# The first two grams of a gated linear recurrence, made as column sums of elementwise products

### What is the reference?

```python
def gla_chunk_scan(q, k, log_f, v):
    """S_t = diag(f_t) S_{t-1} + k_t v_t^T, o_t = S_t^T q_t; chunkwise, q, k, log_f, v: (B, S, H, d), float32"""
    ...
        b = jnp.cumsum(lfx, axis=2)
        rel = b[:, :, :, None, :] - b[:, :, None, :, :]
        decay = jnp.exp(jnp.where(causal, rel, -jnp.inf))
        scores = jnp.einsum('bhtk,bhsk,bhtsk->bhts', qx, kx, decay)
        o = (jnp.einsum('bhts,bhsv->bhtv', scores, vx)
             + jnp.einsum('bhtk,bhkv->bhtv', qx * jnp.exp(b), state))
    ...

def hgrn2_bidirectional(q, f_fwd, f_bwd, inp, gate, lb, norm_gain):
    ...
    o_f = gla_chunk_scan(qh, k_f, lf_f, vh)
    o_b = flip(gla_chunk_scan(flip(qh), flip(k_b), flip(lf_b), flip(vh)))
    o = o_f + o_b
    ...
```

### What was edited?

The gram of level -1 is used on its diagonal alone, and that of level 0 on pairs of neighbours. Both are now sums over channels of an elementwise product of keys and queries. VectorE makes the product (128 x 512), ScalarE copies it to a rounded high part, VectorE takes the rest, and TensorE multiplies a 128 x 128 matrix of ones with both. Every row of the result holds the sums; level -1 is multiplied by the identity when it is kept, and level 0 goes through its mask as before.

```diff
+        products_hi = nc.alloc_sbuf_tensor_at("products_hi", [P, 512], F32R, offset=wide_place + 4 * 512)[:, :]
+        products_lo = nc.alloc_sbuf_tensor_at("products_lo", [P, 512], F32R, offset=wide_place + 4 * 1544)[:, :]
+        ones = sb("ones", [P, P], F32R)
...
+                def products_high(u, l):
+                    act.wait_ge(S.paired, 2 * u + l + 2)
+                    if u or l == 0:
+                        act.wait_ge(S.grams, (LEVELS + 1) * u + 1 if l == 0 else (LEVELS + 1) * (u - 1) + 2)
+                    act.activation(products_hi, EQ[:, 1] if l < 0 else EQ[:, 3], ACT.Copy).then_inc(S.pair_hi, 1)
...
                             if d == 5:
+                                products_high(u, -1)
                                 act.wait_ge(S.rec_prep, 2 * u + 2)
...
-                                act.wait_ge(S.mixed, (LEVELS + 1) * u + l + 1)
+                                if u or l:
+                                    act.wait_ge(S.mixed, LEVELS * u + l)
                                 act.activation(crossed(EQ[:, 0], 0, L, l), crossed(PI, 0, 512 + L, l),
                                                ACT.Exp).then_inc(S.decays, 1)
+                                if l == 0:
+                                    products_high(u, 0)
...
+                def products_low(u, l):
+                    products = EQ[:, 1] if l < 0 else EQ[:, 3]
+                    dve.wait_ge(S.pair_hi, 2 * u + l + 2)
+                    dve.tensor_tensor(products_lo, products, products_hi.bitcast(F32), ALU.subtract).then_inc(S.pair_lo, 1)
...
-                                dve.tensor_tensor(keys(-1), EQ[:, 0], EQ[:, 1], ALU.add).then_inc(S.mixed, 1)
+                                link(dve.tensor_tensor(keys(-1), EQ[:, 0], EQ[:, 1], ALU.add))
+                                dve.tensor_tensor(keys(-1), keys(-1), q, ALU.mult).then_inc(S.paired, 1)
+                            if d == 5:
+                                products_low(u, -1)
...
-                                    ins = dve.tensor_copy(S_diag, src)
+                                    ins = dve.tensor_tensor(S_diag, ident[:, None, :].broadcast_to([P, 4, P]), src, ALU.mult)
...
                                 dve.tensor_tensor(EQ[:, 3], q, EQ[:, 0], ALU.mult).then_inc(S.mixed, 1)
+                                if l == 0:
+                                    dve.wait_ge(S.mixed, LEVELS * u + 1)
+                                    dve.tensor_tensor(crossed(EQ[:, 3], 0, 1, 0), crossed(EQ[:, 3], 0, 1, 0),
+                                                      crossed(keys(0), 1, -1, 0), ALU.mult).then_inc(S.paired, 1)
...
+                        for u in range(4):
+                            if s == REC[u] + FIRST_LEVEL:
+                                products_low(u, 0)
...
-                        pe.wait_ge(S.mixed, n + 1)
...
+                        if l <= 0:
+                            pe.wait_ge(S.pair_hi, 2 * u + l + 2)
+                            mm(dst, ones[:, :], products_hi, stop=False)
+                            pe.wait_ge(S.pair_lo, 2 * u + l + 2)
+                            mm(dst, ones[:, :], products_lo, start=False).then_inc(S.grams, 1)
+                            continue
+                        pe.wait_ge(S.mixed, LEVELS * u + l + 1)
                         for b in range(4):
                             h, st = divmod(b, 2)
                             tt = 1 - st if l == LEVELS - 1 else st
```

More of the change, by code:

```diff
@@ L168, in build @@
         stage = sb("stage", [P, MT, CW])
-        wide = sb("wide", [P, 1028 + 1024])
+        wide_place = nc.sbuf_base
+        wide = sb("wide", [P, 1028 + 1028])
         scores = wide[:, 0:1028]
         probsT = wide[:, 1028:2052]
+        products_hi = nc.alloc_sbuf_tensor_at("products_hi", [P, 512], F32R, offset=wide_place + 4 * 512)[:, :]
+        products_lo = nc.alloc_sbuf_tensor_at("products_lo", [P, 512], F32R, offset=wide_place + 4 * 1544)[:, :]
         ropes = sb("ropes", [P, 2, MT * 4 * ROT])
@@ L288, in build @@
             staged roped turned tanhed scored masked probs probs_turned probs_copied attended
-            normed branch_turned branch_hi branch_lo lb_ready rec_prep rec_exp logs_ready mixed grams
+            normed branch_turned branch_hi branch_lo lb_ready rec_prep rec_exp logs_ready mixed paired pair_hi pair_lo grams
             decays scanned kept rec_out rec_squared rec_rstd_ready rec_y gated summed out_half out_squared out_summed
@@ L914, in _ @@
                 dve.memset(warm[:, :], 0.0).then_inc(warm_ready, 1)
+                dve.wait_ge(warm_ready, 1)
+                dve.tensor_scalar(ones[:, :], warm[:, :], 0.0, 1.0, ALU.mult, ALU.add)
                 for layer in range(DEPTH):
@@ L1312, in level_grams @@
                             tt = 1 - st if l == LEVELS - 1 else st
-                            qq = q if l < 0 else EQ[:, 3]
                             ins = mm(dst[:, b * P:(b + 1) * P], keys(l)[:, h * T + st * P:h * T + (st + 1) * P],
-                                     qq[:, h * T + tt * P:h * T + (tt + 1) * P])
+                                     EQ[:, 3, h * T + tt * P:h * T + (tt + 1) * P])
                         ins.then_inc(S.grams, 1)
```

### Where does the old version spend its time?

How to read it: one execution, slowest core, us unless ns; L and a number is a source line. 1 busy time by engine, 2 the same in 40 slices (tenths; PEclk the granted TensorE clock), 3 DMA queues, 4 the chain that set the end, 5 groups by cost and what they waited for, 6 DMA issues and landing times.

```text
span 2182.4 us, 25662 instructions
## 1 busy us (share of the span) xinstructions
PE 2169.1 (99%) x10158; PEld 1813.2 (83%) x10158; DVE 1412.5 (65%) x1865; ACT 1071.1 (49%) x1057; POOL 1300.7 (60%) x591
## 2 busy tenths in 40 slices
PE   9999999999999999999999999999999999999998
PEld 7888888888888888888878888888888888888887
DVE  6872358878666785654378623688796566855633
ACT  5434444546556564434454434445566566544443
POOL 4455544446685768666544555443476857776664
PEclk9999999999999999999999999999999999999999
DMA  8555544445444444655565554453544444546554
GB/s 317 193 194 194 181 162 174 151 177 176 171 174 174 174 174 162 252 194 186 191 213 192 194 193 173 166 179 137 191 174 174 174 174 161 185 161 252 194 187 152
DMA packets 59606, 403.64 MB, mean 185 GB/s; under 512 B 6752, under 2 KB 6880, under 8 KB 12000
## 3 DMA queue, kind: packets, MB, share of 16 engines
q1 hardware_dynamic: 59344, 401.98, 51.6%
q10 hardware_dynamic: 144, 0.03, 0.0%
HBM read 397.79 MB, written 4.19 MB: 184 GB/s over the span
## 4 chain that ended last, share of the span: by engine, by line
PE 93%; DVE 2%; POOL 2%; ACT 2%; issue 1%; DMA 0%; SPq 0%; DVEq 0%; POOLq 0%; ACTq 0%
PE acc L1194 86%; PE side L1194 6%; PE side L1362 1%; ACT w_hi L441 1%; DVE w_lo L444 1%; POOL arena L566 0%; DVE arena L997 0%; POOL arena L569 0%; DMA raw<-w_stream 0%; DVE wide L896 0%; POOL w_lo L444 0%; POOL arena L567 0%; POOL arena L586 0%; DVE arena L1007 0%; DVE arena L995 0%
## 5 line engine op out<-in xcount | busy, mean ns | idle before, releaser
L444 POOL TENSOR_TENSOR w_lo<-raw,w_hi 128x768 fp32r<-128x768 f32 x367 | 1056.2, 2878 | 845.6 <-ACT w_hi L441 845.5
L441 ACT ACTIVATE w_hi<-raw 128x2048 fp32r<-128x2048 f32 x366 | 701.0, 1915 | 983.4 <-PE acc L1194 977.0
L444 DVE TENSOR_TENSOR w_lo<-raw,w_hi 128x1280 fp32r<-128x1280 f32 (+1 forms) x371 | 596.1, 1608 | 673.9 <-ACT w_hi L441 672.1
L1194 PE MATMUL acc<-w_hi,xT_hi 128*128 128x512 f32 x2112 | 654.6, 393 | 2.5 <-DVE w_hi L922 1.7
L1194 PE MATMUL acc<-w_hi,xT_lo 128*128 128x512 f32 x2112 | 647.8, 389 | 0.0
L1194 PE MATMUL acc<-w_lo,xT_hi 128*128 128x512 f32 x2112 | 528.1, 392 | 1.3 <-DVE w_lo L444 1.0
L1194 PEld LDWEIGHTS acc<-w_hi,xT_lo 128*128 128x128 f32 x2112 | 396.5, 188 | 83.5 <-DVE xT_lo L420 0.2
L1194 PEld LDWEIGHTS acc<-w_hi,xT_hi 128*128 128x128 f32 x2112 | 392.2, 188 | 81.7 <-DVE w_hi L922 1.9
L1194 PEld LDWEIGHTS acc<-w_lo,xT_hi 128*128 128x128 f32 x2112 | 392.1, 188 | 81.0 <-DVE w_lo L444 1.8
L896 DVE STREAM_TRANSPOSE arena<-stage 32x256 f32<-32x256 f32 (+1 forms) x480 | 204.9, 427 | 7.1
L1194 PEld LDWEIGHTS side<-arena 128*128 128x128 f32 x864 | 117.3, 191 | 10.8 <-DVE arena L1034 2.3
(11 more groups left out here) (148 smaller groups left out, 1910.6 us busy)
## 6 DMA issues: line engine op xcount, KB each, us to landing
raw<-w_stream SPq DMA_DIRECT2D x367, 1024.0 KB, 4.8
x_out<-arena SPq DMA_DIRECT2D x16, 256.0 KB, 2.6
arena<-x_turned_in SPq DMA_DIRECT2D x4, 512.0 KB, 8.5
arena<-x_in SPq DMA_DIRECT2D x2, 1024.0 KB, 16.0
arena<-x_in SPq DMA_DIRECT2D x4, 512.0 KB, 5.7
wide<-post_in SPq DMA_DIRECT2D x2, 1024.0 KB, 6.9
arena<-x_out SPq DMA_DIRECT2D x4, 512.0 KB, 5.7
raw<-w_stream SPq DMA_DIRECT2D x2, 512.0 KB, 6.0
```

The lines of the kernel that those rows point to most:

```text
L441: return act.activation(w_hi[:, g % 2, :], raw[:, g % LANDING, :], ACT.Copy)
L444: return eng.tensor_tensor(w_lo[:, g % LANDING, cols], raw[:, g % LANDING, cols], w_hi[:, g % 2, cols].bitcast(F32), ALU.subtract)
L1194: return pe.matmul(out, a, b, start=start, stop=stop)
```

### How long did it take before?

| what | before |
|---|---|
| median of 3 runs | 2184.67 us (2184.38 to 2184.84) |
| profiled execution, its own time | 2184.47 us |
| span of that profile | 2182.4 us |
| TensorE busy | 2169.1 us, 99% |
| TensorE weight loads (overlap the products) | 1813.2 us, 83% |
| VectorE busy | 1412.5 us, 65% |
| ScalarE busy | 1071.1 us, 49% |
| GpSimd busy | 1300.7 us, 60% |
| chain that ended last: products into `acc` / `side` | 86% / 6% of the span |

### What did the forecast say?

The prediction took TensorE, busy for 99% of the span, to bound the kernel. Its terms, -7.3 + 2 x (4.5 + 2 + 1) = +7.7 us, gave 2192 us, with a range of 2180 to 2198 us.

### What happened to the run time?

Slower: a run takes 2.0% more time than it did.

The changed kernel takes 2227.49 us (median of 5 runs, 2225.89 to 2228.66) against 2184.67 us: 42.8 us more, a ratio of 1.0195 with a 95% interval of 1.0184 to 1.0207. The profiled execution took 2228.64 us, its span is 2226.8 us, and the mean granted clock of TensorE is 0.991 of full speed, where it was 0.999 before.

What follows compares the result with a forecast made beforehand.

Steps and rivals of the forecast that it cites:

- Shorter grams: TensorE, 16 grams over two levels, four units and two layers: two products replace four f32 ones, 7.3 us less.
- The waits of first and fourth unit: TensorE at the level 0 gram, waiting for VectorE: 2 us in the first unit, 4 to 5 in the fourth.
- the forecast 530.1: First unit, VectorE: transposes end at 527.34 us and four additions carry this to about 530.1, against a gram at 528.76.
- VectorE's operations at a fixed length: VectorE, each gram: an added product and rest take about 0.7 us each, by the 0.69 us of the same shape.
- ScalarE's wait: ScalarE waits for the product ahead of a weight copy: 1 us a layer, put as an estimate.
- Two readings of the prediction: Fourth unit: VectorE has no idle time; whole kernel: about 2179 us if waits are half as long and shorter products count.

### Why was the prediction wrong in size?

The prediction said slower, at 2192 us within 2180 to 2198; the kernel took 2227.49 us. The direction was right and so was the main place, the level 0 gram of the first and fourth unit; the sum was less than a fifth of the loss: 7.7 us against 42.8.

**The main cause.** The change moves work from TensorE to VectorE in steps where, in the first and fourth unit, VectorE has next to no idle time ahead of the level 0 gram, and TensorE, which works in order, then waits for the level 0 product: 20.9 us for its rounded copy and 10.5 us for its rest, 25.8 us of the two in the first and fourth unit, where the kernel before waited 1.1 us in all for VectorE's products at its grams. In the 17 us ahead of the level 0 gram VectorE of the kernel before waited for 0, 3.2, 5.5 and 1.4 us in the four units. With the same sums made only in the second and third unit, and ScalarE's first copy put behind its logarithms, the kernel took 2181.20 us, 3.3 us less than before.

- **Shorter grams (7.3 us saved): right in kind, a little large.** Two products with ones start 0.23 us apart, and a unit without waits is 0.80 us shorter: with ScalarE's copy of the level -1 product moved behind its logarithms, the second and third unit each showed that. By that number 2 x 4 x 0.80 = 6.4 us are to be had.

- **The waits of first and fourth unit (2 and 4.5 us a layer): right in kind, far too small, and the step that failed.** The prediction added operations of 0.7 us to an otherwise unchanged VectorE program, ahead of the level 0 gram. TensorE's waits at that gram were 4.6 and 8.3 us a layer, and with what follows from them and the 0.9 us that the prediction credited for shorter grams put back, the first unit lost 8.0 us (7.06 net) and the fourth 10.9 (10.00 net). In the first unit the rest was ready at 534.1 us, 3.7 later than the forecast 530.1 with the 0.3 us added by which the trace is late there. With level 0 alone as sums the kernel took 2193.77 us and the fourth unit waited 4.4 us: the arithmetic held for one half of the change and left out what the other half does to it. With level -1 alone it took 2200.43 us. Together the halves lose 42.8 us, alone 8.4 (level 0) and 15.0 (level -1).

- **VectorE's operations at a fixed length: wrong, and it is why those waits came out too small.** The prediction took 0.7 us for each added operation and left the older ones as they were. In the first unit a weight operation took 2.98 us where 1.49 was usual, two operations on the logarithms of the gates 3.00 where they had taken 1.41, and the level 0 product over neighbouring pairs 1.41 in place of 0.69: 3.8 us more, about as much as the rest was late against the forecast. In the fourth unit the two on the logarithms took 4.58 us, the pair product 1.21 and its rest 1.48: 4.5 of the 5.3 us by which the rest came later behind the level -1 gram than forecast. Over the 16 operations on the logarithms in the kernel the median went from 0.75 to 2.33 us. GpSimd was at work beside each of the lengthened ones. The Trainium skill, page "SBUF — State Buffer", section "Who interferes with whom", says that a VectorE instruction with two SBUF inputs and a GpSimd instruction that reads SBUF contend for a port pair that is locked, and that the order of issue decides which of them is blocked. The trace agrees: GpSimd's operation ended at 521.04 us and VectorE's, begun behind it at 519.41, at 522.39, one undisturbed length later within 0.2 us. With level 0 alone as sums the two on the logarithms took 1.41 us again in the first and in the fourth unit. No run kept GpSimd out of the way while everything else stayed, so this share of the lateness is read from the traces and not tested by itself.

- **ScalarE's wait (1 us a layer, an estimate): the cheapest term was one of the largest.** ScalarE copied the level -1 product ahead of two logarithms and a weight copy, so it stood idle for 3.44 us, and the weight copy began at 517.21 us instead of 513.61. Behind that, VectorE's and GpSimd's weight work fell together. With the copy behind the logarithms the kernel took 2211.47 us, 16 us less. Three quarters of that came back in the second and third unit, which the prediction said should not wait: they added 4.14 and 0.83 us a layer, and with the copy moved each was 0.80 us shorter than before.

- **Two readings of the prediction don't come out of its own numbers.** VectorE isn't without idle time in the fourth unit: its level 0 product began after a wait of 1.44 us for ScalarE. And with all its waits halved the prediction's sum gives 2184.9 us, not 2179; that figure needs the waits of the level 0 grams gone.

- **The clock: left out.** Behind the waits TensorE's granted clock was 0.50 of full speed (1.2 of 2.4 GHz), and the eight products with the low part of the weights took 3.42 us in the first unit from their start to the start of what follows, where the same eight took 1.84 one step earlier. With TensorE kept busy through the waits the clock stayed at 1.00 and the kernel took 2218.43 us, 9.1 us less. The Trainium skill, page "TensorE: Matmul & The Clock Gate", section "What's actually happening", gives the same two levels; the rows here show no third that lasts.

- **One wait behind another.** The prediction priced the wait that it saw. With TensorE's direct wait taken away (its two level 0 products read operands that are always there, so their scores are other numbers), the kernel took 2212.30 us, because the weight copy behind ScalarE's wait for the same product became the next to hold it up (17.0 us). With that wait taken away as well, by ScalarE's copies put later, it took 2203.64 us, and the level 1 gram waited (17.7 us). Each time VectorE was late, in the first and fourth unit above all. In the first unit's trace 1.4 us of that lateness at the level 0 product are added operations and 3.1 us older ones made longer; no run tested that split.

### What carries over to other kernels?

Work that is taken off a bound engine is only saved if the engine that gets it has idle time in those very steps; a mean busy share (65% here) doesn't show that, the timeline of the step does. Where an in-order engine waits for a new product, ask what stands behind that wait in its program: here the weight copy behind a copy of 0.63 us cost up to 4.32 us. And when a delay moves two engines' work together, don't price their operations by the lengths that they had apart.

### What did the runs show of the hardware?

- A VectorE operation that was lengthened beside GpSimd ended a fixed time behind the end of the GpSimd operation that had begun before it. In the kernel after that holds for all 116 lengthened ones looked at (products, rests, and the operations on logarithms and weights): 68 of 128 x 512 ended 0.54 to 0.55 us behind (0.69 to 0.74 us alone), 48 of 128 x 1280 ended 1.34 to 1.35 us behind (1.49 alone). The 12 that ran at their own length and ended ahead of GpSimd's had begun within 0.02 us of it.
- VectorE's product over neighbouring pairs (every second element of 128 x 512) took 1.21 to 1.41 us in all eight executions, against 0.69 us for the plain product of that size. GpSimd was at work beside all eight, and each ended 0.54 to 0.55 us behind GpSimd's operation, as the plain products did, so the trace shows no price of the step of two elements.
- Idle TensorE was dear twice: the wait itself, and then half clock for a stretch of about 5 us in which it was already busy again (0.64, 0.50 and 0.57 in the stretches from 532.0 to 539.8 us, then 1.00). Filling the waits with products whose results are thrown away made the kernel 9.1 us faster.
